# A hybrid gMLP / SSD / mixture-of-experts encoder on eight cores: token scatters one chunk at a time, a third B/C buffer, and expert results stored in tile order

### Which function is being tuned?

```python
h = rmsnorm(x, norm1_g) * (1.0 + scale1) + shift1
zg, z, xbc, dt_raw = jnp.split(h @ w_in + b_in, IN_SPLITS, axis=-1)
y_a = gmlp_mixer(zg, ...)                  # per chunk of 128 tokens
y_b = ssd_mixer(z, xbc, dt_raw, ...)       # Mamba-2 scan, both directions, 2 B/C groups
x = x + gate1 * (concat([y_a, y_b]) @ w_out)
h = rmsnorm(x, norm2_g) * (1.0 + scale2) + shift2
# hierarchical MoE: top-1 of 4 groups, then top-2 of its 8 experts
w_k = softmax(top_v) * p_g                 # (T, 2)
for e in range(32):
    a = silu(t @ w1[e]) * (t @ w3[e])      # 1024 -> 256
    out = out + comb[:, e:e + 1] * (a @ w2[e])   # 256 -> 1024, comb has 2 nonzeros a row
return rmsnorm(x + gate2 * out, final_g)
```

### What was edited?

- **Token scatters.** GpSimd issues the two scatters of one chunk in each period f from 7 on, and no longer the eight of four chunks in every fourth. The last four chunks follow after the loop, as before.
- **B and C.** They have three buffers. The load of chunk f+2 is issued in period f, and waits for the use of C of chunk f-1.
- **Expert results.** Each tile's 128 result rows are stored by SyncE, contiguously, in the order of the tiles. In the combine GpSimd gathers, with two indirect DMAs a chunk, the two rows of each token. The positions are worked out by VectorE in `places`, which is called in iterations 12 and 16 of the expert loop.
- **VectorE's order in the expert loop.** Before: product with silu of tile i, copy of the transposed tile i-1, gate product of tile i-1. Now: copy of tile i-1, gate product of tile i-2, product with silu of tile i.

```diff
-    ys_d = dsc("ys_s", [2 * S, D], BF16)
+    ys_d = dsc("ys_s", [NTL * 128, D], BF16)
...
-    BCc = [K.take("BCc%d" % i, [128, 2, 256], BF16) for i in range(2)]
+    BCc = [K.take("BCc%d" % i, [128, 2, 256], BF16) for i in range(3)]
...
             e.wait_ge(v_cf, c)
-            e.wait_ge(d_bc[c % 2], 32 * (c // 2 + 1))
+            e.wait_ge(d_bc[c % 3], 32 * (c // 3 + 1))
             e.wait_ge(v_mx, upto(c - 1))
             for g in range(2):
-                ins = e.matmul(bk(6 + g), lhsT=BCc[c % 2][:, 0, g * 128:(g + 1) * 128],
+                ins = e.matmul(bk(6 + g), lhsT=BCc[c % 3][:, 0, g * 128:(g + 1) * 128],
                                rhs=xw2[:, g * 8:(g + 1) * 8, :].rearrange("p h d -> p (h d)"), start=True, stop=True)
...
-    def router_scatter(g, r):
-        g.wait_ge(v_ix, r + 1)
-        if r == 0:
+    def router_scatter(g, c):
+        g.wait_ge(v_ix, c // 4 + 1)
+        if c == 0:
             g.wait_ge(d_tok, 16)
             g.wait_ge(d_f, 6 * 16)
-        for c in range(4 * r, 4 * r + 4):
-            for kk in range(2):
-                g.indirect_dma_start(out=tok_d[:, :], out_offset=IOA(ap=idx_all[:, c, kk:kk + 1], axis=0),
-                                     in_=tokv[:, c, kk:kk + 1], in_offset=None).then_inc(d_tk, 16)
+        for kk in range(2):
+            g.indirect_dma_start(out=tok_d[:, :], out_offset=IOA(ap=idx_all[:, c, kk:kk + 1], axis=0),
+                                 in_=tokv[:, c, kk:kk + 1], in_offset=None).then_inc(d_tk, 16)
...
-            if f >= 7 and f % 4 == 3 and f < NCH + 3:
-                router_scatter(g, (f - 7) // 4)
+            if 7 <= f < NCH + 3:
+                router_scatter(g, f - 7)
...
         def bcload(c):
-            if c >= 2:
-                q.wait_ge(p_S, NO + c - 1)
-            q.dma_start(out=BCc[c % 2][:, 0, :], in_=B_d[c]).then_inc(d_bc[c % 2], 16)
-            q.dma_start(out=BCc[c % 2][:, 1, :], in_=C_d[c]).then_inc(d_bc[c % 2], 16)
+            if c == 3:
+                q.wait_ge(p_S, NO + 1)
+            if c > 3:
+                q.wait_ge(p_yo, NO + c - 3)
+            q.dma_start(out=BCc[c % 3][:, 0, :], in_=B_d[c]).then_inc(d_bc[c % 3], 16)
+            q.dma_start(out=BCc[c % 3][:, 1, :], in_=C_d[c]).then_inc(d_bc[c % 3], 16)
...
         bcload(1)
+        bcload(2)
         xsload(1)
         yload(1)
         for f in range(NCH + 4):
             if f + 2 < NCH and f >= 0:
                 xsload(f + 2)
-            if 2 <= f + 1 < NCH:
-                bcload(f + 1)
+            if 3 <= f + 2 < NCH:
+                bcload(f + 2)
             if 3 <= f + 2 < NCH and f > 0:
...
+        v.tensor_tensor(out=dlp[:], in0=aa[:, 16:48], in1=aa[:, 15:47], op=ALU.subtract).then_inc(*Q.up())
+        v.tensor_copy(out=ebp[:], in_=ebase).then_inc(*Q.up())
...
+    def places(v, Q, h):
+        big = yg[h][:].rearrange("p k d -> p (k d)").bitcast(F32).rearrange("p (s e) -> p s e", e=32)
+        ph = pf[:, h * NCH:(h + 1) * NCH]
+        if h == 0:
+            v.tensor_copy(out=pf[:], in_=idx_all[:].rearrange("p c k -> p (c k)")).then_inc(*Q.up())
+        v.wait_ge(Q.sem, Q.n)
+        v.tensor_tensor(out=big, in0=bcl(ph, [128, NCH, 32]), in1=bcm(ebp[:], [128, NCH, 32]), op=ALU.is_ge).then_inc(*Q.up())
+        v.wait_ge(Q.sem, Q.n)
+        v.tensor_tensor(out=big, in0=big, in1=bcm(dlp[:], [128, NCH, 32]), op=ALU.mult).then_inc(*Q.up())
+        v.wait_ge(Q.sem, Q.n)
+        v.tensor_reduce(out=pg[:, h * NCH:(h + 1) * NCH], in_=big, axis=AX.X, op=ALU.add).then_inc(*Q.up())
+        if h == 1:
+            v.wait_ge(Q.sem, Q.n)
+            v.scalar_tensor_tensor(out=pf[:], in0=pg[:], scalar=-128.0, in1=pf[:], op0=ALU.mult, op1=ALU.add).then_inc(*Q.up())
+            v.wait_ge(Q.sem, Q.n)
+            v.tensor_copy(out=IDXP[:].rearrange("p c k -> p (c k)"), in_=pf[:]).then_inc(v_li.sem, 1)
+
     def dve_experts(v, Q):
-        for i in range(-1, NTL + 1):
+        for i in range(-1, NTL + 2):
+            if i in (12, 16):
+                places(v, Q, (i - 12) // 4)
+            j = i - 1
+            if 0 <= j < NTL:
+                v.wait_ge(*p_A.to(j + 1))
+                if j >= 2:
+                    v.wait_ge(*p_Y.to(j - 1))
+                v.tensor_copy(out=aT[j % 2][:].rearrange("p k l -> p (k l)"), in_=bk(1).bitcast(BF16)[:, 0:256]).then_inc(v_aT.sem, 1)
+            j = i - 2
+            if 0 <= j < NTL:
+                v.wait_ge(*p_Y.to(j + 1))
+                if j == 0:
+                    v.wait_ge(*d_g2.to(1))
+                if j >= 4:
+                    v.wait_ge(*d_ys[j % 4].to(j // 4))
+                v.tensor_tensor(out=yst[j % 4][:], in0=bk(4 + 2 * (j % 2), 2), in1=gate2_bc[:], op=ALU.mult).then_inc(v_ys.sem, 1)
             j = i
             if 0 <= j < NTL:
                 v.wait_ge(*a_s.to(j + 1))
                 if j >= 2:
                     v.wait_ge(*p_A.to(j - 1))
                 v.tensor_tensor(out=at[j % 2][:], in0=bk(2 + j % 2)[:, 256:512], in1=s1[j % 2][:], op=ALU.mult).then_inc(v_a.sem, 1)
...
-            j = i - 1
-            if 0 <= j < NTL:
-                v.wait_ge(*p_A.to(j + 1))
-                if j >= 2:
-                    v.wait_ge(*p_Y.to(j - 1))
-                v.tensor_copy(out=aT[j % 2][:].rearrange("p k l -> p (k l)"), in_=bk(1).bitcast(BF16)[:, 0:256]).then_inc(v_aT.sem, 1)
-                v.wait_ge(*p_Y.to(j + 1))
-                if j == 0:
-                    v.wait_ge(*d_g2.to(1))
-                if j >= 4:
-                    v.wait_ge(*d_ys[j % 4].to(j // 4))
-                v.tensor_tensor(out=yst[j % 4][:], in0=bk(4 + 2 * (j % 2), 2), in1=gate2_bc[:], op=ALU.mult).then_inc(v_ys.sem, 1)
 
...
-        router_scatter(g, NCH // 4 - 1)
+        for c in range(NCH - 4, NCH):
+            router_scatter(g, c)
...
-        for n in range(NTL + 6):
+        for n in range(NTL):
...
-            j = n - 6
-            if j >= 0:
-                t = t_no(j)
-                g.wait_ge(*v_ys.to(j + 1))
-                g.indirect_dma_start(out=ys_d[:, :], out_offset=IOA(ap=IDXS[:, t:t + 1], axis=0), in_=yst[j % 4][:], in_offset=None,
-                                     bounds_check=bY, oob_is_err=False).then_inc(d_ys[j % 4].sem, 16)
+        for i in range(4):
+            g.wait_ge(*d_ys[i].to((NTL + 3 - i) // 4))
+        g.wait_ge(*v_li.to(5))
+        for c in range(NCH):
+            if c >= 4:
+                g.wait_ge(*v_c.to(c - 3))
+            for k in range(2):
+                g.indirect_dma_start(out=yg[c % 4][:, k, :], out_offset=None, in_=ys_d[:, :], in_offset=IOA(ap=IDXP[:, c, k:k + 1], axis=0),
+                                     bounds_check=bY, oob_is_err=False).then_inc(d_yg[c % 4].sem, 16)
...
-        q.wait_ge(*v_ys.to(1))
-        q.dma_start(out=fing_bc[:], in_=fing.partition_broadcast(128)).then_inc(d_fg.sem, 16)
-        for c in range(4 * NG):
-            q.wait_ge(*v_ys.to(10 + 5 * c))
-            xload(c)
-
-        def yload(c):
-            if c >= 4:
-                q.wait_ge(*v_c.to(c - 3))
-            q.dma_start(out=yg[c % 4][:].rearrange("p k d -> p (k d)"), in_=ys_d[256 * c:256 * c + 256, :].rearrange("(p k) d -> p (k d)", k=2)
-                        ).then_inc(d_yg[c % 4].sem, 16)
+        for j in range(NTL):
+            t = t_no(j)
+            q.wait_ge(*v_ys.to(j + 1))
+            q.dma_start(out=ys_d[t * 128:(t + 1) * 128, :], in_=yst[j % 4][:]).then_inc(d_ys[j % 4].sem, 16)
+            if j == 1:
+                q.dma_start(out=fing_bc[:], in_=fing.partition_broadcast(128)).then_inc(d_fg.sem, 16)
+            if j >= 10 and j % 5 == 0 and (j - 10) // 5 < 4 * NG:
+                xload((j - 10) // 5)
 
         def store(c):
             q.wait_ge(*v_o.to(c + 1))
...
-        for i in range(4):
-            q.wait_ge(*d_ys[i].to((NTL + 3 - i) // 4))
-        for c in range(4):
-            yload(c)
         for g in range(NCH // 4 + 1):
             if g >= 2 and 4 * (g + NG - 2) < NCH:
                 q.wait_ge(*d_o[(g - 2) % NG].to(4 * ((g - 2) // NG + 1)))
                 for c in range(4 * (g + NG - 2), 4 * (g + NG - 1)):
                     xload(c)
             for k in range(4):
-                if 4 * g + 4 + k < NCH:
-                    yload(4 * g + 4 + k)
                 if g > 0:
                     store(4 * g - 4 + k)
         for i in range(NG):
```

More of the change, by code:

```diff
@@ L257, in build_nc @@
     wex = K.take("wex", [128, NCH, 5], F32)
+    dlp, ebp = K.take("dlp", [128, 32], F32), K.take("ebp", [128, 32], F32)
+    pf, pg = K.take("pf", [128, 2 * NCH], F32), K.take("pg", [128, 2 * NCH], F32)
+    IDXP = K.take("IDXP", [128, NCH, 2], I32)
     K.at = K.lo
@@ L1078, in build_nc @@
     d_h, d_xr, d_x1 = sems("d_h", 3), sems("d_xr", 3), sems("d_x1", 3)
-    d_yl, d_xl, d_bc, d_h2 = sems("d_yl", 2), sems("d_xl", 2), sems("d_bc", 2), sems("d_h2", 2)
+    d_yl, d_xl, d_bc, d_h2 = sems("d_yl", 2), sems("d_xl", 2), sems("d_bc", 3), sems("d_h2", 2)
```

(15 more changed lines are left out.)

### What did one profiled run look like?

How to read it: one execution, slowest core, us unless ns; L and a number is a source line. 1 busy time by engine, 2 the same in 40 slices (tenths; PEclk the granted TensorE clock), 3 DMA queues, 4 the chain that set the end, 5 groups by cost and what they waited for, 6 DMA issues and landing times.

```text
span 2339.3 us, 35133 instructions; the slowest of 8 cores (2302.7 to 2339.3 us)
## 1 busy us (share of the span) xinstructions
PE 1643.5 (70%) x10118; PEld 825.8 (35%) x10118; DVE 1414.6 (60%) x2452; ACT 1001.0 (43%) x1625; POOL 427.6 (18%) x484
## 2 busy tenths in 40 slices
PE   1658888898874898778595969697428878787100
PEld 1324444444432444334242434343214434343000
DVE  3437678876654687567584858586513333333777
ACT  4335665665652655435353545453213333332221
POOL 1000000000000000102010102020236676666000
PEclk9879999999987999879798989898759898888555
DMA  9787876664579566868777676676246765755497
GB/s 258 176 176 182 213 204 183 177 167 117 108 202 238 139 152 144 77 146 78 154 90 152 98 155 105 148 106 131 50 153 199 246 232 204 232 179 191 162 320 251
DMA packets 183803, 391.64 MB, mean 167 GB/s; under 512 B 78008, under 2 KB 94268, under 8 KB 178242
## 3 DMA queue, kind: packets, MB, share of 16 engines
q1 hardware_dynamic: 133314, 242.02, 35.0%
q0 software_dynamic: 50304, 147.38, 32.7%
HBM read 451.49 MB, written 166.77 MB: 264 GB/s over the span
## 4 chain that ended last, share of the span: by engine, by line
PE 38%; DMA 28%; DVE 15%; issue 12%; SPq 3%; POOL 2%; ACT 1%; DVEq 1%; POOLq 0%; another core or an unknown queue 0%; ACTq 0%
DMA BCc<-C_s 10%; PE PS L1098 9%; DMA wt<-wc_s,IDXW 7%; PE PS L1193 6%; PE PS L362 5%; PE PS L1702 4%; PE PS L346 3%; DMA yg<-ys_s 3%; DMA RR<-cs_s 2%; PE PS L1720 2%; DMA adab<-w_ada 1%; DMA jb<-w_ada 1%; PE PS L1115 1%; DMA winx<-w_in 1%; PE PS L375 1%
## 5 line engine op out<-in xcount | busy, mean ns | idle before, releaser
L1098 PE MATMUL PS<-wz,hTc 128*128 128x512 bf16 x1536 | 375.5, 388 | 15.3 <-DVE rsw L1275 10.8
L1760 DVE TENSOR_TENSOR yst<-PS,gate_bc 128x1024 bf16<-128x1024 f32 x95 | 116.3, 1224 | 264.0 <-PE PS L1720 264.0
L1702 PE MATMUL PS<-wt,hsT 128*128 128x512 bf16 x760 | 206.5, 421 | 82.1 <-DMA wt<-wc_s,IDXW 80.5
L1098 PEld LDWEIGHTS PS<-wz,hTc 128*128 128x128 bf16 x1536 | 152.0, 100 | 200.4 <-issue 35.1
L346 PE MATMUL PS<-hT,winx 128*128 128x512 bf16 x768 | 193.2, 400 | 4.7 <-DVE hT L709 4.7
L1734 ACT ACTIVATE hsT<-PS 128x1024 bf16<-128x1024 bf16 x95 | 97.3, 1024 | 154.8 <-PE PS L1693 154.8
L1702 PEld LDWEIGHTS PS<-wt,hsT 128*128 128x128 bf16 x760 | 74.9, 105 | 169.9 <-issue 114.0
L594 ACT ACTIVATE pre<-PS,bxbc_t 128x512 bf16<-128x512 f32 x96 | 66.0, 689 | 153.8 <-PE PS L346 153.5
L1193 PE MATMUL PS<-wout,yTb 128*128 128x512 bf16 x512 | 129.5, 398 | 2.2 <-issue 2.2
L1220 ACT ACT_TABLE_LOAD x32 | 41.1, 1283 | 197.4 <-PE PS L1099 193.6
L375 PE MATMUL PS<-RR,gT 128*128 128x512 bf16 x256 | 100.8, 394 | 32.0 <-DMA RR<-cs_s 19.3
(11 more groups left out here) (299 smaller groups left out, 3409.9 us busy)
## 6 DMA issues: line engine op xcount, KB each, us to landing
wc_s<-w13p POOLq DMA_DIRECT2D x64, 512.0 KB, 10.3
xin<-x SPq DMA_DIRECT2D x32, 512.0 KB, 7.4
jb<-w_ada SPq DMA_DIRECT2D x32, 512.0 KB, 4.5
y_s<-yt SPq DMA_DIRECT2D x32, 512.0 KB, 7.1
wc_s<-w2p POOLq DMA_DIRECT2D x32, 512.0 KB, 11.6
yv<-y_s SPq DMA_DIRECT2D x32, 512.0 KB, 4.0
xr<-x SPq DMA_DIRECT2D x32, 512.0 KB, 4.2
x_s<-xr SPq DMA_DIRECT2D x32, 512.0 KB, 9.5
```

The costliest lines, as they stand in the source:

```text
L1098: e.matmul(bk(b + n), lhsT=hTc[c % 3][:, k, :], rhs=wz[:, k, c0:c0 + 512], start=(k == 0), stop=False)
L1702: ins = e.matmul(bk(2 + j % 2), lhsT=hsT[j % 3][:, k, :], rhs=wt[j % NSTR][:, k * 512:(k + 1) * 512], start=(k == 0), stop=(k == 7))
L1760: v.tensor_tensor(out=yst[j % 4][:], in0=bk(4 + 2 * (j % 2), 2), in1=gate2_bc[:], op=ALU.mult).then_inc(v_ys.sem, 1)
```

### What were the times without the change?

| what | value |
|---|---|
| time before, median of 3 runs (lowest to highest) | 2346.58 us (2334.34 to 2375.09) |
| profiled execution: own time / span of its slowest core | 2340.9 us / 2339.3 us |
| spans of the eight cores | 2302.7 to 2339.3 us |
| busy: TensorE, VectorE, ScalarE, GpSimd | 70%, 60%, 43%, 18% |
| forward pass, 1300 to 1560 us (260 us): TensorE / VectorE busy | 210.50 / 182.19 us |
| same stretch: granted TensorE clock, DMA share | 0.91, 0.69 |
| experts, 1650 to 2130 us (480 us): TensorE / VectorE / GpSimd busy | 343.16 / 179.41 / 280.31 us |
| same stretch: granted clock, DMA share | 0.84, 0.59 |
| combine, 2160 to 2339 us (179 us): TensorE / VectorE busy, DMA share | 10.36 / 137.65 us, 0.69 |

### What was expected?

The prediction took TensorE to bound the forward pass, except when scatters delay B and C, and DMA the combine. It summed 2346 - 100 (forward pass) - 15 (experts) + 5 (`places`) + 12 (combine) = 2248 us, range 2190 to 2305 us.

### What happened to the run time?

The kernel now needs 4.4% less time.

| | before | after |
|---|---|---|
| median of 10 runs each (lowest to highest) | 2354.47 us (2334.34 to 2390.36) | 2294.02 us (2232.93 to 2358.28) |
| ratio, after to before | | 0.9558, 95% interval 0.949 to 0.9626 |
| profiled execution, own time / slowest core's span | 2340.9 / 2339.3 us | 2230.1 / 2228.4 us |

4.4% of about 2350 us are some 104 us.

The account below looks back on a forecast made before the run.

Parts of the forecast that it names:

- The main cause: Forward pass: eight token scatters in one of four periods fill the DMA engines as B and C are asked for; 102.3 us.
- I take off 100 us: Forward pass: with two scatters a period and B and C asked for one period earlier, the load lands in time; -100 us.
- The prediction's rival: Forward pass: scatters delay xs and y loads, returning the 100 us; gathers cost 30 us more: 2350 us; within 2%: 0.12.
- The few us of clock: Forward pass: the first product after a stall runs at half rate; a few us come back, not counted.
- The size of a scatter, 4.8 us: Forward pass: one token scatter costs an estimated 4.8 us, from a B and C load of 38.56 us for eight.
- about 10 us of a period: Forward pass: the two scatters now in each period take about 10 us of some 27 us.
- a load itself takes about as long as the buffers allow, so I take off only 15 us: Experts: GpSimd loses 96.5 us of scatters, so weights are asked for sooner; of 80.5 us of waits only 15 us go.
- The 5 us for `places`: Experts: some ten operations of about 1 us on VectorE beside a pipeline that TensorE sets; +5 us.
- the same bytes now come as 64 indirect gathers; I add 12 us: Combine, bound by DMA: gathers of 1.0 us each, some 65 us of GpSimd in 163 us, in pieces half as long; +12 us.

### Why the prediction came near, and where its steps missed

The time forecast was 2248 us, 98 us less than before; the ratio of 0.956 makes that 104 us. In the profiles the forward pass, the experts and the combine give -74, -32 and -10 us, and the spans -121 us in the mean of the cores. Against these means the sum had 26 us too much in the forward pass, 22 us too little in the experts, and a combine with the wrong sign, 22 us off. That the total came near is in part luck: errors of opposite sign cancelled. The range, 2190 to 2305 us, holds the median of 2294 us.

**The main cause was named rightly.** It is that the token scatters no longer come eight together just when the forward pass asks for its next chunk. On the slowest core TensorE waited 102.3 us for B and C before, and on no core at all after, and the forward pass fell from 864 to 790 us in the mean. With all scatters moved out of it, and B and C in two buffers as before, it took 772 us. Spreading the scatters alone took the kernel from 2368 us to 2301 to 2333 us. The third buffer alone took it to 2322 and 2333 us, but let VectorE wait 63.6 us for xs, the next load, in its stead. With both, the spread takes the burst away and the buffer covers the loads of B and C that are still late: with the spread alone one core waited 77 us for them.

**The step "I take off 100 us" was mis-sized.** It took the waits of the slowest core, 102.3 us, as gone with nothing in their place; on the eight cores they were 40 to 118 us. On that core the forward pass went from 888 to 796 us, and in the mean the change got 74 us. With every scatter moved out of it the forward pass took 772 us on all eight cores. So there were 92 us to be had in the mean (an estimated 95 us on four cores against the kernel before on the same chip) and 116 us on that core, and 18 and 24 us are still paid. The prediction's rival, that the scatters delay every period's loads of xs and y, is in part what happened: TensorE's waits for yb, which VectorE makes after its work on the loaded xs and y, rose from 35.8 to 76.3 us on the slowest core, the longest, 16.8 us, behind an xs load of 42 us. The prediction had left these waits as they were. A third buffer of xs added to the change gained nothing (2252 to 2281 us, 0.957 of before): the wait moved on to the y load, 54.6 us on one core. The few us of clock that the prediction named and did not count did come back: the granted clock rose from 0.89 to 0.94 on the slowest cores.

**The size of a scatter, 4.8 us, was an average over a crowd.** It was a load of 38.56 us divided by the eight scatters ahead of it. Issued after the forward pass, with hardly anything beside them, 64 scatters took 111 us, 1.7 us each, at a DMA share of 0.49: an estimated 0.85 us of all sixteen engines each. In the forward pass of the kernel after they raise the DMA share from 0.58 to 0.88 in the mean of the cores, for the same GB/s. That is 150 of 500 us for some 40 scatters (two in each period of 790 / 32 = 24.7 us), an estimated 3.7 us of the engines each. So the prediction's "about 10 us of a period" for two scatters was nearly right for what they hold, but the engines are then close to full, which the prediction did not reckon with.

**The step "a load itself takes about as long as the buffers allow, so I take off only 15 us" failed.** It dealt with the expert stage, where the gain expected was an earlier load of weights. The experts became 32 us shorter, while the wait for weights on the slowest core stayed (80.5 and 76.3 us). Before, GpSimd issued three indirect DMAs a tile back to back, 3.96 us a tile, and was slower than TensorE, which took 3.3 us a tile where nothing was late, although the page shows GpSimd busy for only 18% of the span. Without the scatter of results it waits for TensorE. The scatter had a second price on four of the cores: VectorE waited 84 to 150 us there, by the program most likely for results of four tiles before to land, and TensorE in turn 33 to 56 us for VectorE's copy. These cores gained 46 us, the other four 18 us. VectorE's new order adds little to the new store: with the old one put back into the changed kernel the experts took 409 us for 403. What the order would give without the new store was not run. The 5 us for `places`, where VectorE works out the positions of the rows, were too many: its six large operations are 1.2 us each, and TensorE's waits for VectorE's product in the whole stage came to 2 to 12 us a core.

**The step "the same bytes now come as 64 indirect gathers; I add 12 us" had the wrong sign.** The combine became 10 us shorter. The bytes did not bind it. The loads of rows stood in SyncE's queue behind stores that wait for VectorE (53.9 us of such waits on the slowest core), and so were asked for late: they took 6.5 to 12.4 us in the chain that ended last, and VectorE waited 19.3 us for them, for 9.3 us after. With the rows still contiguous but loaded by GpSimd, the combine took 152 us, for 165 before and 155 with the gathers, and VectorE waited 7 to 9 us a core. The gathers themselves cost 3 us. By the Trainium skill, page "DMA: Bandwidth & Descriptors", section "Issuing engines are not separate DMA queues", DMAs from several engines share the same sixteen DMA engines, and spreading them over issuing engines saves only the time to initiate them. Here SyncE's issues of these loads are 0.46 us each, but the 13 us that the move gave were for the most part VectorE's waits for loads that were asked for late, so it saved more than the time to initiate them.

**What stays open.** The expert and combine edits alone gained nothing, 2368 to 2373 us against 2368 us, although their two stages were 35 us shorter: the untouched forward pass was 916 us long, an estimated 28 us more than in the kernel before on that chip. Enlarging the buffer of results alone, which moves the token list to another address, gave a ratio of 1.015 with an interval from 0.995 to 1.036; on cores 0 to 3 the spans were 26 us longer (2335 to 2348 us in four runs, for 2306 to 2319 us), and the forward pass an estimated 28 us. So the larger buffer has a price, and both runs give it the same size. That it comes from scatters that cost more at the new address is likely, not shown, and no run has the whole change with the old address.

### What carries over to other kernels?

A burst of tiny transfers hurts whoever asks for data next: spread it first and buffer after that, since one more buffer for one tile handed the wait to the next tile with two here, and credit no more than what the stage gains with the suspect taken out. Judge an issuing engine by its time per tile within the stage and by whether it ever waits, not by its busy share of the span. A load that stands in program order behind a store that waits is a late load; issue it from an engine on which nothing stands ahead of it.

### What did the runs show of the hardware that was not expected?

- Scatters of 128 elements of 4 bytes hold the DMA engines far beyond their bytes: with none of them the forward pass moved 144 GB/s at a DMA share of 0.58, with two a period 142 GB/s at 0.93 on the slowest core. The Trainium skill, "DMA: Bandwidth & Descriptors", section "Specifications", puts 512 bytes as the least transfer for line rate and a read-modify-write below it; the direction agrees with these rows, the mechanism no run here shows.
- The same scatter holds the sixteen engines for an estimated 3.7 us among other loads (0.30 of 500 us for 40 scatters), and for an estimated 0.85 us with hardly anything beside it (0.49 of 111 us for 64), where GpSimd's issue of 1.27 us each sets the pace.
- An unused enlargement of one device-memory buffer went with a kernel 1.5% slower (0.995 to 1.036), and with spans 26 us longer on cores 0 to 3, where the means of the four runs with it and the four without do not overlap.
- In the kernel before, the same program took 452 us for the experts on cores 0 to 3 and 418 us on cores 4 to 7, with the results scattered; with them stored in tile order, 406 and 400 us.
- With the scatters out, the eight cores agree in the forward pass within 2 us (771.4 to 772.9); with them in bursts they differ by 67 us (829 to 897). The spread between cores went with the contention.
